# Attention scores issued two items ahead, and the expert one-hot operands built by VectorE and ScalarE

**Profiler page.** One profiled execution on the slowest core, in us unless ns is written; L12 is line 12 of the kernel. 1 busy time (PEld: TensorE's weight loads), 2 busy tenths in 40 slices (PEclk: granted clock), 3 DMA queues, 4 the chain that ended last, 5 costly groups with the idle time before them and its releaser, 6 DMA issues.

```text
span 9440.0 us, 99207 instructions; the slowest of 8 cores (9370.4 to 9440.0 us)
## 1 busy us (share of the span) xinstructions
PE 6287.6 (67%) x31820; PEld 3028.8 (32%) x31820; DVE 3215.6 (34%) x7091; ACT 1366.3 (14%) x2705; POOL 696.8 (7%) x582
## 2 busy tenths in 40 slices
PE   7789954444577776797743643343788888888880
PEld 1144424444122122243321332232433333333330
DVE  0034003333311211222224176767233333333344
ACT  0032113333200100100000111111211111111100
POOL 0000000000110301222202000000000000000003
PEclk9899965555688887898866876666999999999995
DMA  7754321110122123232242401010433333333322
GB/s 242 229 114 105 73 50 19 19 19 10 28 72 87 54 89 101 96 106 99 97 122 93 113 23 45 23 45 23 116 94 94 94 94 94 94 93 93 91 63 85
DMA packets 556094, 779.09 MB, mean 83 GB/s; under 512 B 256592, under 2 KB 368464, under 8 KB 526100
## 3 DMA queue, kind: packets, MB, share of 16 engines
q1 hardware_dynamic: 482489, 612.83, 21.1%
q0 software_dynamic: 73104, 159.92, 9.0%
HBM read 739.27 MB, written 146.64 MB: 94 GB/s over the span
## 4 chain that ended last, share of the span: by engine, by line
PE 55%; DVE 17%; DMA 12%; issue 8%; ACT 5%; POOL 2%; DVEq 1%; SPq 0%; ACTq 0%; another core or an unknown queue 0%; POOLq 0%
PE ps L988 11%; PE ps L1002 9%; PE ps L586 6%; PE ps L650 5%; PE ps L227 4%; PE ps L687 3%; PE ps L439 3%; PE ps L142 2%; DMA wada<-w_ada 2%; PE ps L295 2%; PE ps L974 2%; DVE UT L982 2%; DVE At L932 2%; DMA wfA<-Wf 2%; DMA wfB<-Wf 2%
## 5 line engine op out<-in xcount | busy, mean ns | idle before, releaser
L988 PE MATMUL ps<-u2T,UT 128*128 128x512 bf16 x4096 | 1002.7, 408 | 278.7 <-DVE UT L982 278.7
L1002 PE MATMUL ps<-Vb,GA 128*128 128x512 bf16 x4096 | 966.7, 378 | 60.5 <-DVE acc L1008 25.6
L1008 DVE TENSOR_TENSOR acc<-ps,acc 128x512 f32<-128x512 f32 x992 | 683.0, 691 | 284.9 <-PE ps L1002 276.1
L988 PEld LDWEIGHTS ps<-u2T,UT 128*128 128x128 bf16 x4096 | 416.1, 104 | 832.7 <-issue 437.1
L650 PE MATMUL ps<-vtok,wfB 128*128 128x512 bf16 x2048 | 516.5, 418 | 223.1 <-DMA wfB<-Wf 207.9
L1002 PEld LDWEIGHTS ps<-Vb,GA 128*128 128x128 bf16 x4096 | 334.9, 96 | 687.2 <-issue 420.2
L439 PE MATMUL ps<-VHh,PTA 64*64 64x65 bf16 x2048 | 157.9, 240 | 550.3 <-ACT PTB L426 550.3
L992 DVE TENSOR_TENSOR GA<-gsb,Gl 128x1024 bf16<-128x1024 bf16 x128 | 88.6, 692 | 1160.5 <-ACT gsb L990 1141.6
L939 PE MATMUL ps<-At,Bt 128*128 128x128 f32 x2048 | 440.3, 322 | 34.6 <-DVE At L932 10.9
L932 DVE TENSOR_SCALAR At<-iota_sb,tr 128x128 f32<-128x128 f32 x1024 | 400.0, 391 | 10.8 <-ACT tr L927 10.8
L142 PE MATMUL ps<-wada,scT 128*2 128x512 f32 x768 | 346.8, 613 | 69.5 <-DMA wada<-w_ada 69.5
(11 more groups left out here) (220 smaller groups left out, 7544.0 us busy)
## 6 DMA issues: line engine op xcount, KB each, us to landing
Ur<-peer_u SPq DMA_DIRECT2D x128, 1024.0 KB, 5.6
wada<-w_ada SPq DMA_DIRECT2D x24, 4096.0 KB, 17.2
Vb<-peer_v POOLq DMA_DIRECT2D x128, 512.0 KB, 5.2
Kf_scr<-kout SPq DMA_DIRECT2D x128, 256.0 KB, 2.0
G_scr<-Gst SPq DMA_DIRECT2D x8, 4096.0 KB, 16.4
Gl<-G_scr SPq DMA_DIRECT2D x128, 256.0 KB, 3.1
wblk<-w_in POOLq DMA_DIRECT2D x12, 2048.0 KB, 18.1
hz_tok<-ytok SPq DMA_DIRECT2D x24, 1024.0 KB, 5.1
```

The source lines that it names most:

```text
L988: kb.op('pe', lambda e: e.matmul(ps[:], lhsT=UT[nb % 2][:, k, :], rhs=u2T[:, k, tb * 512:(tb + 1) * 512], start=(k == 0), stop=(k == 15)), ...
L1002: kb.op('pe', lambda e: e.matmul(ps[:], lhsT=GA[gb_][:, ai, tt * 128:(tt + 1) * 128], rhs=Vb[gb_][:, ai, db * 512:(db + 1) * 512], start=( ...
L1008: kb.op('dve', lambda e: e.tensor_tensor(out=acc[:, tt, db * 512:(db + 1) * 512], in0=ps[:], in1=acc[:, tt, db * 512:(db + 1) * 512], op=A ...
```

**Old kernel.**

| | us |
|---|---|
| time, median of 3 runs (9600.12 to 9825.95) | 9605.4 |
| the profiled execution's own time | 9441.03 |
| its span, slowest core | 9440.0 |
| PE busy | 6287.6 (67%) |
| DVE busy | 3215.6 (34%) |
| ACT busy | 1366.3 (14%) |
| attention loop, from 1386 to 2358 us of the span | 972 |
| first to last At of the one-hot build, with the top-key searches between | 5452.0 to 6654.8 |

**Reference program.**

```python
    s_lat = jnp.einsum('brjqhd,brjkhd->bhrjqk', q_blk, k_blk).astype(jnp.float32) * scale + bias
    s_lat = jnp.where(mask, s_lat, NEG_INF)
    s_ctx = jnp.einsum('brjqhd,bchd->bhrjqc', q_blk, k_ctx).astype(jnp.float32) * scale
    p = jax.nn.softmax(jnp.concatenate([s_lat, s_ctx], axis=-1), axis=-1).astype(v.dtype)
...
    idx = jnp.take_along_axis(cand_i, pos, axis=-1)
    g = jax.nn.softmax(top_s, axis=-1).astype(u.dtype)
...
        act = jax.nn.gelu(jnp.einsum('td,tkd->tk', ut, expert_u[it]), approximate=False)
        return jnp.einsum('tk,tkd->td', gt * act, expert_v[it])
```

**Change tried.** The attention gets three buffers in place of two for scores and probabilities, and issues scores two items ahead. The item's output goes to one of four 128-column slots of PSUM bank 6, and the transposes behind the loop use banks 0 and 1. In the one-hot build one DVE comparison writes both one-hot matrices (256 columns), and ACT writes At as the first of them times the gate.

```diff
-        tmpA = [sb('tmpA%d' % i, [64, 512], F32) for i in range(2)]
-        tmpB = [sb('tmpB%d' % i, [64, 256], F32) for i in range(2)]
-        PTA = [sb('PTA%d' % i, [64, 512], BF16) for i in range(2)]
-        PTB = [sb('PTB%d' % i, [64, 512], BF16) for i in range(2)]
-        rz = [sb('rz%d' % i, [64, 1], F32) for i in range(2)]
+        tmpA = [sb('tmpA%d' % i, [64, 512], F32) for i in range(3)]
+        tmpB = [sb('tmpB%d' % i, [64, 256], F32) for i in range(3)]
+        PTA = [sb('PTA%d' % i, [64, 512], BF16) for i in range(3)]
+        PTB = [sb('PTB%d' % i, [64, 512], BF16) for i in range(3)]
+        rz = [sb('rz%d' % i, [64, 1], F32) for i in range(3)]
...
         def emit_rest(n):
             h, (i, e0, ns, dr0, ci) = items[n]
             hb = h % 2
-            nb = n % 2
-            psA, psB, psO = t.ps[nb], t.ps[2 + nb], t.ps[4 + nb]
+            nb = n % 3
+            so = n % 4
+            ok_ = ('psO', so)
+            psA, psB = t.ps[nb], t.ps[3 + nb]
+            psO = t.ps[6][:, so * 128:(so + 1) * 128]
...
         emit_st(0)
+        emit_st(1)
         for n in range(len(items)):
-            if n + 1 < len(items):
-                emit_st(n + 1)
+            if n + 2 < len(items):
+                emit_st(n + 2)
             emit_rest(n)
...
-            Bt = [sb('Bt%d' % i, [128, 128], F32) for i in range(4)]
+            Bt = [sb('Bt%d' % i, [128, 2, 128], F32) for i in range(4)]
...
                 for tok in range(128):
                     ab = tok % 4
-                    kb.op('dve', lambda e: e.tensor_scalar(out=At[ab][:], in0=iota128[:], scalar1=tr3[:, 0, tok:tok + 1], scalar2=tr3[:, 2, tok:tok + 1],
-                                                           op0=ALU.is_equal, op1=ALU.mult), r=['iota128', 'tr3'], w=[('At', ab)])
-                    kb.op('dve', lambda e: e.tensor_scalar(out=Bt[ab][:], in0=iota128[:], scalar1=tr3[:, 1, tok:tok + 1], scalar2=None,
-                                                           op0=ALU.is_equal), r=['iota128', 'tr3'], w=[('Bt', ab)])
+                    ohk = ('Bt', ab)
+                    in1 = bass.AP(tr3[:].tensor, tr3[:].offset + tok, [pst(tr3[:]), [128, 2], [0, 128]])
+                    in0 = bass.AP(iota128[:].tensor, iota128[:].offset, [pst(iota128[:]), [0, 2], [1, 128]])
+                    kb.op('dve', lambda e: e.tensor_tensor(out=Bt[ab][:], in0=in0, in1=in1, op=ALU.is_equal), r=['iota128', 'tr3'], w=[ohk])
+                    kb.op('act', lambda e: e.activation(out=At[ab][:], in_=Bt[ab][:, 0, :], func=AF.Copy, scale=tr3[:, 2, tok:tok + 1]),
+                          r=[ohk, 'tr3'], w=[('At', ab)])
                     pg = 1 + (gq % 2)
                     psg = t.ps[pg]
                     oap = bass.AP(psg[:].tensor, psg[:].offset + ab, [pst(psg[:]), [4, 128]])
-                    kb.op('pe', lambda e: e.matmul(oap, lhsT=Bt[ab][:], rhs=At[ab][:], start=True, stop=True),
+                    kb.op('pe', lambda e: e.matmul(oap, lhsT=Bt[ab][:, 1, :], rhs=At[ab][:], start=True, stop=True),
                           r=[('At', ab), ('Bt', ab)], w=[('ps', pg)])
```

More of the change, by code:

```diff
@@ L389, in emit_st @@
             hb = h % 2
-            nb = n % 2
+            nb = n % 3
             if i == 0:
                 emit_loads(h)
-            psA, psB = t.ps[nb], t.ps[2 + nb]
+            psA, psB = t.ps[nb], t.ps[3 + nb]
             q_ap = QT[hb][:, i * 64:(i + 1) * 64]
@@ L399, in emit_st @@
                 else:
-                    dst, dk = psB[0:64, (s_ - 8) * 64:(s_ - 7) * 64], ('ps', 2 + nb)
+                    dst, dk = psB[0:64, (s_ - 8) * 64:(s_ - 7) * 64], ('ps', 3 + nb)
                 kb.op('pe', lambda e: e.matmul(dst, lhsT=KT[hb][:, (e0 + s_) * 64:(e0 + s_ + 1) * 64], rhs=q_ap, start=True, stop=True),
@@ L404, in emit_st @@
                 kb.op('pe', lambda e: e.matmul(psB[0:64, 256 + s_ * 64:256 + (s_ + 1) * 64], lhsT=KT[hb][:, (36 + s_) * 64:(37 + s_) * 64],
-                                               rhs=q_ap, start=True, stop=True), r=rk, w=[('ps', 2 + nb)])
+                                               rhs=q_ap, start=True, stop=True), r=rk, w=[('ps', 3 + nb)])
         def emit_rest(n):
@@ L417, in emit_rest @@
                                                               in1=MB[hb][:, dr0 + 8:dr0 + 12, :].rearrange("p a b -> p (a b)"),
-                                                              op0=ALU.mult, op1=ALU.add), r=[('ps', 2 + nb), ('MB', hb)], w=[('tmpB', nb)])
+                                                              op0=ALU.mult, op1=ALU.add), r=[('ps', 3 + nb), ('MB', hb)], w=[('tmpB', nb)])
                 kb.op('dve', lambda e: e.tensor_tensor(out=tmpA[nb][:], in0=tmpA[nb][:], in1=rm[:, ci, 0:8, :].rearrange("p a b -> p (a b)"),
@@ L426, in emit_rest @@
             kb.op('act', lambda e: e.activation(out=PTB[nb][:, 256:512], in_=psB[0:64, 256:512], func=AF.Exp, scale=scale),
-                  r=[('ps', 2 + nb)], w=[('PTB', nb)])
+                  r=[('ps', 3 + nb)], w=[('PTB', nb)])
             tot = ns + 4
@@ L439, in emit_rest @@
                 kb.op('pe', lambda e: e.matmul(psO[0:64, 0:65], lhsT=lt, rhs=VH[hb][:, vr, :], start=(s_ == 0), stop=(s_ == tot - 1)),
-                      r=[('PTA', nb), ('PTB', nb), ('VH', hb)], w=[('ps', 4 + nb)])
-            kb.op('dve', lambda e: e.reciprocal(out=rz[nb][:], in_=psO[0:64, 64:65]), r=[('ps', 4 + nb)], w=[('rz', nb)])
+                      r=[('PTA', nb), ('PTB', nb), ('VH', hb)], w=[ok_])
+            kb.op('dve', lambda e: e.reciprocal(out=rz[nb][:], in_=psO[0:64, 64:65]), r=[ok_], w=[('rz', nb)])
             kb.op('act', lambda e: e.activation(out=na_all[:, i, h * 64:(h + 1) * 64], in_=psO[0:64, 0:64], func=AF.Identity,
-                                                scale=rz[nb][:, 0:1]), r=[('ps', 4 + nb), ('rz', nb)], w=[('na', i)])
+                                                scale=rz[nb][:, 0:1]), r=[ok_, ('rz', nb)], w=[('na', i)])
         emit_st(0)
+        emit_st(1)
         for n in range(len(items)):
-            if n + 1 < len(items):
-                emit_st(n + 1)
+            if n + 2 < len(items):
+                emit_st(n + 2)
             emit_rest(n)
@@ L464, in stage_att @@
             for g in range(2):
-                ps = t.ps[6 + g]
+                ps = t.ps[g]
                 for fc in range(4):
                     kb.op('pe', lambda e: e.transpose(ps[:, fc * 64:(fc + 1) * 64], nrm[nb][:, (g * 4 + fc) * 128:(g * 4 + fc + 1) * 128],
-                                                      t.ident[0:64, 0:64]), r=[('nrm', nb), 'ident'], w=[('ps', 6 + g)])
+                                                      t.ident[0:64, 0:64]), r=[('nrm', nb), 'ident'], w=[('ps', g)])
                 kb.op('act', lambda e: e.activation(out=mergedT[:, 8 + g * 4:8 + (g + 1) * 4, i * 64:(i + 1) * 64],
                                                     in_=ps[:, 0:256].rearrange("p (a b) -> p a b", b=64), func=AF.Identity),
-                      r=[('ps', 6 + g)], w=['mergedT'])
+                      r=[('ps', g)], w=['mergedT'])
 def stage_filters(kb, t):
```

**Predicted.** The prediction took ACT's order in the one-hot build (At, PE, eviction, next At) to set the pace, with attention unmoved. Its sum was 9605 + 172 for the slower groups + 15 for the clock = 9792 us, range 9690 to 9900.

**Effect.** New time over old: 1.0394, so slower.

The changed kernel took 10107.64 us in the median of 10 runs (9812.46 to 10431.13), the kernel before 9658.51 us in the median of 10 (9442.21 to 10095.37). In some executions of either kernel one die, or both, is granted a lower TensorE clock than in the others, so the comparison takes only executions without that and the rows are of cores without it. The ratio is 1.0394, 95% interval 1.0325 to 1.0462: 3.9% slower.

The account below looks back on a forecast made before the run.

Parts of the forecast that it names:

- the ring: One-hot build: four At on ACT, PE's products, eviction, then next At; 2.48 us a group against 1.81 us, 172 us in all.
- its term for the clock: One-hot build: PE's clock might fall from about 0.83 to 0.50, about 0.2 us a group, 50 us; 15 us added.
- Attention, said to move by 0 us within 10: Attention loop: scores issued two items ahead leave DVE's order as it was, so 0 us, within 10.
- The way in which the forecast could have ended on the faster side: Attention loop: earlier scores save 1 us in each of 256 items, about 9540 us; faster by over 2% given 0.04.
- DVE no longer the limit of the build: One-hot build: one DVE operation of twice the size, estimated from a 411 ns row, no longer bounds the loop.
- the term of 0.76 us: One-hot build: time from the end of an At operand over PE's weight load to the eviction, 0.76 us a group.
- The weight given to the fall: One-hot build: the possible clock fall, priced at another 50 us, was weighed in part and added as 15 us.

**Why the prediction had the direction and the mechanism right and the size wrong.**

The change made the kernel 3.9% slower (ratio 1.0394, interval 1.0325 to 1.0462; 9812.46 us at the lowest against 9442.21 us). The main cause is the order of work on ACT in the one-hot build. ACT builds four At, then must evict the same group's product before it may build the next group's At, so At, PE's products and the eviction run one after another. A group of four tokens takes 3.33 us in place of 1.81 us. With only the eviction moved behind the next group's At, nothing else changed, most groups take 1.85 us and the kernel is back at 1.0059 of before (1.0016 to 1.0103).

The forecast was 9792 us, 1.9% over the 9605 us before, with a chance of 0.50 for a change within 2% and 0.46 for a slowdown of more. It saw the ring, and the step that failed is its term for the clock: 15 us were added where the low clock cost 167.7 us. That is 153 of the 195 us by which the forecast for the build was short (187 us forecast, 382.3 us measured); the ring at the high clock makes the other 43 us.

- **Attention, said to move by 0 us within 10: right.** The item's chain goes bias on DVE, exponentials, value matmuls, reciprocal on DVE, next bias, and scores that are ready earlier are not on it. With the attention part alone the loop took 963.4 us on core 6, which took 967.4 us before, and the lowest time was 9437.92 us against 9435.24 us. The way in which the forecast could have ended on the faster side, 1 us off each of 256 items, did not occur.
- **DVE no longer the limit of the build: right.** DVE's one operation of twice the size was priced by a row of 411 ns and measures 425 ns in the mean, and DVE idles 1.63 us a group.
- **The ring At, PE, eviction, next At: right in kind.** The forecast's sum was 2.48 us for a group: 0.84 + 0.38 us for four At, 0.76 us from there to the eviction, 0.50 us for the eviction. To see it at the high clock, four useless matmuls of 128x512 were put behind each group's last product, where PE waits; the clock rose to 0.97 and the group measured 2.61 us. The parts: 0.49 us from eviction to the first At, 0.61 us from there to PE's first weight load (5483.58 to 5484.19), 1.51 us from there to the next eviction (5485.70). In the forecast's terms, the four At take 1.26 us against 1.22 us, the eviction 0.49 us against 0.50 us, and the term of 0.76 us measures 0.86 us, the wait in the eviction's line. Over 256 groups the high-clock ring costs 0.80 us x 256 = 205 us, by the stretch itself 214.6 us, where 172 us was forecast.
- **The clock: this step failed.** The forecast named the fall to 0.50, priced it at 0.2 us a group, 50 us in all, and added 15 us for it. With the change the clock was 0.50 in all eight builds, and it cost 167.7 us (1585.1 us from first to last At, against 1417.4 us with the added matmuls and a clock of 0.97). In a group of the steady ring that is 0.72 us, 3.33 less 2.61. Even 50 us added in full would have given 9827 us, so it was the price that failed, more than the weight given to it. The price was too low because the sum was left in its high-clock form, with only PE's last product on the ring and the first three hidden behind ACT's At. At the high clock that holds: four products occupy PE for 1.33 us beside 1.26 us of At. At 1.2 GHz they occupy it for 2.04 us, and the ring becomes 0.49 us to the first At, 0.61 us to PE, and 2.23 us of all four products up to the eviction (5494.32 to 5496.55), 3.33 us. ACT's spacing has dropped out, and PE's own pace is in.

That pace could be read before the change. Behind each search for top keys PE starts at the low clock, and the first stretch of products of the kernel before shows it:

```profile
5452.60:5456.40 3.80, 3.71 (x16) 3.68 (x17) 3.80 (x18) 0.60 (x1) 0.00 (x0) 0.50 0.02 4
```

PE is busy 3.71 of 3.80 us with 16 matmuls, two for each product, at a clock of 0.50: about 1.9 us for four products, more than the 1.22 us that the forecast gave to four At. In the kernel before the clock then rose, to 0.94 from 5456.40 to 5461.00; with the ring it stayed at 0.50 to the end of the build.

- **The weight given to the fall was too small.** The rows of before pointed to it: in the attention loop, where PE waited in every item and was busy 426.02 of 972 us, the clock was 0.50. The forecast ring of 2.48 us leaves PE with a wait in each group as well. The forecast also took 0.83 for the build's clock, from a window of 94 us in which the search for the next tile's keys had begun; a build by itself ran at 0.95, so there was more to lose.

By these sizes the sum would have been, with 382 us in the build and 4 us back in the attention, near 9605 + 378 = 9983 us, over the range's 9900 us. The measured ratio times 9605.4 us is 9984 us. The two agree so closely in part by luck: the one is a difference of stages on one core, the other a ratio of whole runs, and core 3's span grew by 346.4 us.

The Trainium skill bears on two facts behind this. The Trainium skill, ScalarE: Activation LUTs, section What ACT_TABLE_LOAD costs, gives an ACTIVATE with one pointer operand (here the scale, the gate of each row) about 280 ns + 0.833 ns for each element; for the 128 elements of At that makes 387 ns, an estimate by that page. The trace agrees, 389 ns in the median. The Trainium skill, PSUM — Partial Sum Buffer, section Engine vs sequencer instructions, says that ScalarE's queue is strictly first in, first out. The trace agrees: DVE starts the next group's Bt at 5495.23, but ACT, which waits 1.57 us for the eviction's operand, builds no At from them before the eviction at 5496.55; the first follows at 5497.04.

The split did not win in the better order either. With the eviction moved, most groups took 1.85 us, 1.94 us in the mean, and DVE had needed 1.81 us for both matrices: it built At and Bt of a token in 0.45 us. What holds the 1.85 us is not ACT's own work, an estimated 1.66 us a group, but the chain round a buffer: At, its product, the next Bt, which has to wait until PE has read that buffer, and the next At. Whether more buffers would take the split below 1.81 us was not tried.

**What to carry to other kernels.**

When work is moved to an engine that also drains the result, write out that engine's order: if its drain of group n stands ahead of its inputs for group n+1, the pipeline has become a ring, however many buffers there are, and moving the drain one group later breaks it. Work out such a ring twice, at each of TensorE's two clock levels, because the lower clock can change which part is longest: here it put TensorE's four products in the place of ScalarE's four operands. Look for rows of the same operation at the lower clock, for example right behind a stretch in which TensorE idled. More buffers help only where a buffer is what the chain waits for; the reciprocal that stands ahead of the next bias operation on DVE held the attention item at 3.13 us with two buffers and with three.

**What the runs showed of the hardware that was not expected.**

- With waits of 1.29 us in every group the clock stayed at 0.50 for a whole build, in which PE was busy 65.45 of 108 us. With the eviction moved behind the next group's At the waits were 0.38 us, PE was busy 45.94 of 59 us, and the clock was 0.96.
- Adding 1024 useless 128x512 matmuls, four behind the products of each group, shortened the one-hot stretch by 167.7 us. They did not delay the ring: a group's eviction began before the four behind it had ended (the eviction at 5485.70, the four from 5485.39 to 5486.42), and the next group's products came after them, at 5486.84.
- Two fp32 weight loads and two matmuls are recorded for each product of 128x128 (2048 for 1024). Four products take 2.04 us at a clock of 0.50 and 1.33 us at 0.97, 0.18 us a token less; at 0.97 they follow ACT's At, which start 0.29 us apart, so PE alone might be faster still.
- An engine recorded as almost always busy can still be waiting. With the eviction moved ACT was busy 56.03 of 59 us, yet its At started 0.34 to 0.36 us apart, behind DVE's Bt, where 0.29 us was possible.
- The clock of the attention loop was 0.50 with two buffers and with three.
